# Five log-difference subtractions of a linear attention, moved from VectorE to GpSimd

**Profiler page.** One profiled execution on the slowest core, in us unless ns is written; L12 is line 12 of the kernel. 1 busy time (PEld: TensorE's weight loads), 2 busy tenths in 40 slices (PEclk: granted clock), 3 DMA queues, 4 the chain that ended last, 5 costly groups with the idle time before them and its releaser, 6 DMA issues.

```text
span 2401.6 us, 31246 instructions
## 1 busy us (share of the span) xinstructions
PE 2199.4 (92%) x12918; PEld 1776.4 (74%) x12918; DVE 1054.9 (44%) x1460; ACT 605.6 (25%) x1205; POOL 1189.6 (50%) x660
## 2 busy tenths in 40 slices
PE   6987588689999999998987799999999988999999
PEld 5764487567788888875776578888877767888887
DVE  6775453541363113256799562203244565420220
ACT  2233433321322012121321422102114553210210
POOL 4551000465266666663233156666664334666665
PEclk9997699799999999998898999999999999999999
DMA  5220000232133333321111022333322212333332
GB/s 188 84 88 18 2 4 21 62 96 88 38 95 96 97 97 96 97 88 60 45 53 53 18 67 91 98 97 96 101 91 71 62 53 62 97 96 96 97 96 87
DMA packets 49656, 182.55 MB, mean 76 GB/s; under 512 B 5504, under 2 KB 5632, under 8 KB 49280
## 3 DMA queue, kind: packets, MB, share of 16 engines
q1 hardware_dynamic: 49248, 179.10, 23.9%
q10 hardware_dynamic: 288, 1.77, 0.2%
HBM read 178.75 MB, written 2.10 MB: 75 GB/s over the span
## 4 chain that ended last, share of the span: by engine, by line
PE 80%; DVE 13%; ACT 4%; issue 2%; POOL 1%; DMA 0%; ACTq 0%; DVEq 0%; SPq 0%; POOLq 0%
PE PB L1568 22%; PE PB L1569 21%; PE PB L1571 21%; PE PB L1532 11%; DVE AR L890 5%; ACT AR L418 3%; PE PB L1535 1%; PE PB L1550 1%; PE PB L1625 1%; DVE AR L893 1%; DVE HN L893 1%; DVE AR L897 1%; DVE SM L933 1%; POOL WL L402 1%; DVE SM L1340 1%
## 5 line engine op out<-in xcount | busy, mean ns | idle before, releaser
L1569 PE MATMUL PB<-AR_r,WL 128*128 128x512 f32 (+1 forms) x2496 | 963.8, 388 | 0.0
L400 POOL TENSOR_SCALAR WH<-W 128x1024 fp32r<-128x1024 f32 x328 | 353.5, 1078 | 1174.0 <-PE PB L1571 804.2
L402 POOL TENSOR_TENSOR WL<-W,WH 128x1024 fp32r<-128x1024 f32 x328 | 836.3, 2550 | 27.4
L1571 PE MATMUL PB<-AR_r,WH 128*128 128x512 f32 (+1 forms) x2496 | 606.2, 385 | 0.0
L1569 PEld LDWEIGHTS PB<-AR_r,WL 128*128 128x128 f32 x2496 | 475.2, 190 | 97.6 <-issue 4.8
L1571 PEld LDWEIGHTS PB<-AR_r,WH 128*128 128x128 f32 x2496 | 463.5, 189 | 93.0
L1568 PE MATMUL PB<-HN_r,WH 128*128 128x512 f32 x1256 | 506.9, 404 | 0.6 <-POOL WL L402 0.6
L1568 PE MATMUL PB<-AR_r,WH 128*128 128x512 f32 (+1 forms) x1240 | 471.2, 383 | 12.5 <-ACT AR L418 8.1
L418 ACT ACTIVATE AR<-AR 128x512 f32<-128x512 f32 (+4 forms) x278 | 160.6, 616 | 780.9 <-DVE AR L893 680.3
L1532 PE MATMUL PB<-AR 64*64 64x64 f32 (+4 forms) x4496 | 296.8, 261 | 58.9 <-ACT AR L418 38.0
L1532 PEld LDWEIGHTS PB<-AR 64*64 64x64 f32 (+3 forms) x4496 | 237.6, 160 | 98.5 <-issue 43.4
(11 more groups left out here) (101 smaller groups left out, 1070.2 us busy)
## 6 DMA issues: line engine op xcount, KB each, us to landing
W<-weights_in SPq DMA_DIRECT2D x328, 512.0 KB, 3.6
C<-constants_in SPq DMA_DIRECT2D x1, 2784.0 KB, 16.6
H<-x_in SPq DMA_DIRECT2D x4, 512.0 KB, 6.9
h_out<-H SPq DMA_DIRECT2D x8, 256.0 KB, 4.7
AR<-mem_in ACTq DMA_DIRECT2D x1, 1024.0 KB, 5.1
V<-vectors_in ACTq DMA_DIRECT2D x1, 703.0 KB, 4.4
C<-constants_in SPq DMA_DIRECT2D x1, 68.0 KB, 3.4
```

Source lines behind the costliest of these rows:

```text
L400: pool.tensor_scalar(WH[:, u % 2, :], w, 1.0, 1.0, ALU.mult, ALU.mult).then_inc(sems["w_round"], 1)
L402: pool.tensor_tensor(WL[:, u % 2, :], w, WH[:, u % 2, :].bitcast(F32), ALU.subtract)\
L1569: pe.matmul(out, ll, rh, start=False, stop=False)
L1571: ins = pe.matmul(out, lhs(k)[0], rhs(k)[0], start=False, stop=stop and k == KT - 1)
```

**Old kernel.**

- median of 3 runs: 2406.07 us
- profiled execution, its own time: 2403.41 us
- its span: 2401.6 us
- TensorE (PE) busy: 2199.4 us, 92%
- VectorE (DVE) busy: 1054.9 us, 44%
- ScalarE (ACT) busy: 605.6 us, 25%
- GpSimd (POOL) busy: 1189.6 us, 50%
- L400, GpSimd's rounding, 128x1024, x328: 1078 ns each
- L402, GpSimd's subtraction, 128x1024, x328: 2550 ns each
- chain that ended last: PE 80%, DVE 13%, ACT 4%

**Task.**

```python
def gla_chunked(q, k, v, lg):          # 4 heads, dk 64, dv 128, log gates lg
    b = jnp.cumsum(gc, axis=2)
    diff = b[:, :, :, None, :] - b[:, :, None, :, :]
    decay = jnp.exp(jnp.where(causal[:, :, None], diff, -jnp.inf))
    att = jnp.einsum('bhtd,bhsd,bhtsd->bhts', qc, kc, decay)
    ...
def dsa_attention(q, k, v, iq, ik, iw):
    score = einsum('bths,bth->bts', relu(logits), iwb * IDX_HEADS ** -0.5)
    _, idx = lax.top_k(score, topk)    # the same mixer, another group of heads
    ...
```

**Change tried.** GpSimd makes the differences of levels 3 to 7, each after it has split unit `i_q` + 2l + 9, once `lv_in` has reached 2l-2; VectorE no longer makes them, nor waits for `lv_in` ahead of them. Levels 1 and 2 stay on VectorE, before the loop.

```diff
+        POOL_LEVEL = {2 * l + 9: l for l in range(3, 8)}
...
@@ gpsimd, in the loop over units u, behind the split of unit u
                 pool.tensor_tensor(WL[:, u % 2, :], w, WH[:, u % 2, :].bitcast(F32), ALU.subtract)\
                     .then_inc(sems["w_split"], 1)
+                l = POOL_LEVEL.get(u - UNIT["i_q"])
+                if l is not None:
+                    pool.wait_ge(sems["lv_in"], 2 * l - 2)
+                    g, d = GB.rearrange("p a (g n) -> p (a g) n", n=2 ** l), GE[l % 2].rearrange("p a (g n) -> p (a g) n", n=2 ** l)
+                    s = LEVELS[l]
+                    pool.tensor_tensor(d, g, g[:, :, s - 1:s].to_broadcast([P, 1024 // (2 * s), 2 * s]), ALU.subtract)\
+                        .then_inc(sems["lv_d"], 1)
@@ vector, in the loop over i, behind the products of level l + 1
                         tt(GQE, GQ, GEB, ALU.mult).then_inc(*D.inc("ke_in"))
-                    if l + 3 <= 8:
-                        dve.wait_ge(sems["lv_in"], 2 * l + 2)
-                        if l + 2 > 2:
-                            rel(l + 2, GE[l % 2])
                 if i - 1 in QK_AT:
                     a_scale(QK_AT.index(i - 1))
```

**Predicted.** VectorE was taken to set the pace in the second layer's mixer stage, with TensorE's floor not far below. Terms 0.3, 4.7, 0.4 and 1.2 summed to 6.6 us less, rounded down: 2400.0 us, range 2395.5 to 2404.0.

**After the run.** The edit hardly moved the run time (-0.27%).

The kernel takes 2401.73 us (median of 16 runs, 2394.17 to 2407.31) against 2407.79 us before (16 runs, 2400.54 to 2414.5). The ratio is 0.9973, with a 95% interval of 0.9961 to 0.9985: 6.5 us less (0.0027 x 2407.79), between 3.6 and 9.4. The two medians lie 6.1 us apart.

A forecast was written before the change was run, and what follows sets the result against it.

The forecast's parts named there:

- SBUF-only operations of the two engines hold each other up: Near 1222 us: VectorE's 3.25 us subtraction ran beside GpSimd's split, whose subtraction took 3.19 us against a mean of 2.55.
- GpSimd waits for the gate products, so they run undisturbed: Near 1222 us: GpSimd subtracts before its split starts, so VectorE's two products take some 0.8 us less.
- The subtraction at 1200 us: VectorE's subtraction on the chain of waits: only 0.3 us gained, since a top-k end behind it meets a split anyway.
- 4.7 us at 1222: Gain from removing the 3.25 us subtraction and undisturbed products; key scaling and TensorE's start come 4 to 5 us earlier.
- 0.4 us at 1242 and 1.2 at 1259: Gains from the last two subtractions, 1.23 and 1.22 us; at the first, TensorE's own pace swallows about 0.8.
- GpSimd's added work is free: About 2.5 us each; splits start up to half a microsecond late, about 3 us to spare before TensorE needs them.
- GpSimd's subtraction ahead of the key scaling, the way to the other side: GpSimd takes shared access first, 2.4 us each for four levels, 9.6 lost; kernel 2409 us; chance of slower 0.05.

**Why the prediction was right, and where it missed.**

Some names first. A unit is one projection of 128 output columns, counted here from `i_q`; its split is GpSimd's rounding (L400 before, L401 after) and subtraction of the weights. The stage runs from the split of unit 15 to that of unit 30 and took 155.22 us before and 148.03 after, in one profile each. The key scaling is VectorE's operation behind the products near 1222 us, with level 5's subtraction between them before; TensorE waits for it.

**The outcome and its main cause.** The prediction's sum was 6.6 us less, rounded to 2400.0 us (6.1 less) with a range of 2395.5 to 2404.0. Measured were 6.5 us less by the ratio (interval 3.6 to 9.4), 6.1 by the medians, at 2401.73 us. The main cause is a meeting of two engines that no longer happens. TensorE's idle time in the stage fell by 6.0 us, from 20.77 to 14.77. With level 5's subtraction alone on GpSimd it fell by 4.1, and the key scaling came 4.15 us earlier, as with all five moved (4.14). Of these 4.15 us, 2.9 are not VectorE's work that has gone: with nothing moved and only GpSimd's weight split held until VectorE's operations were done, the two products and the subtraction took 3.60 us instead of 6.48, and the key scaling came 2.89 us earlier. The other 1.3 us is the subtraction itself. With the subtraction cut to 32 columns and the split not held, the key scaling came only 1.05 us earlier, and unit 21 0.6 us.

How much of a saved wait shows in the kernel's time is less certain. With level 5 alone moved the kernel took 2.6 us less (interval 0 to 5.3); with only the split held it was not faster at all. With GpSimd's five subtractions cut short, TensorE's idle time fell by the same 6.0 us and the kernel took 4.1 us less (1.2 to 7.0). That sum and measurement agree to 0.1 us is partly luck, as the terms below missed in both directions.

**"SBUF-only operations of the two engines hold each other up."** Shown. VectorE's top-k operations, which also run beside the splits, keep their 0.43 us; products whose operands all lie in SBUF, 1.1 us each otherwise, wait. In the profile after, an operation with one operand in PSUM took 0.68 us beside a split, the next, with both in SBUF, 2.18, and it ended 0.56 us after the split did. The Trainium skill, SBUF — State Buffer, section "Who interferes with whom", says that a VectorE instruction with two SBUF inputs contends with a GpSimd instruction that reads SBUF; the same page of the Trainium skill, section "SBUF: two separate sides", says that the one that starts first has the port pair shared by the two engines for its whole length. The trace agrees with both.

**"GpSimd waits for the gate products, so they run undisturbed."** Right, and it was the step that mattered. The wait stood in the diff only to protect a buffer, and it turned out to order the two engines. The key scaling was predicted 4 to 5 us earlier and came 4.14 earlier.

**The subtraction at 1200 us: 0.3 us predicted, nothing came.** That a later meeting would swallow it was right, the place was another. VectorE's time was given back 5 us later, not at the end of a top-k: it ran 1.2 us ahead into the next split, and an operation of the rope took 2.18 us instead of 0.93. Behind that operation both kernels are at the same point to 0.02 us. VectorE's timeline after, and the split (GpSimd) that it met:

```profile
1206.37 0.68 DVE L898 TENSOR_TENSOR AR<-PB,C 128x512 f32<-128x512 f32 x1
1206.97 2.18 DVE L898 TENSOR_TENSOR AR<-AR,C 128x512 f32<-128x512 f32 x1
```

```profile
1206.19 2.40 POOL L403 TENSOR_TENSOR WL<-W,WH 128x1024 fp32r<-128x1024 f32 x1
```

**4.7 us at 1222: too much for the wait, and no term for the clock.** The prediction's own parts, 3.25 us for the subtraction and 0.8 for the products, make 4.05; for the rest up to 4.7 it gave no source. TensorE's wait before this start fell by 4.14 us, from 6.45 to 2.31. To unit 21 the whole change gained 6.1 us in its profile, as the next unit ran at full clock where it had been lowered. The windows 1220 to 1240, before and after (stretch, length, PE, PEld, DVE, ACT and POOL busy, PEclk, DMA share, GB/s):

```profile
1220.00:1240.00 20.00, 13.97 (x67) 10.69 (x68) 18.29 (x31) 5.69 (x10) 7.57 (x4) 0.83 0.12 30
```

```profile
1220.00:1240.00 20.00, 17.69 (x93) 13.88 (x92) 19.52 (x35) 5.69 (x10) 10.21 (x6) 1.00 0.18 53
```

With level 5 alone moved, and with GpSimd's five subtractions cut short, the same wait of 2.31 us left a clock of 0.91 in that window, and the gain to unit 21 was 4.45 and 4.46 us. So the extra 1.6 us is not the change's to keep, and 1.5 us of it were lost again between units 26 and 30, where the whole change had a clock of 0.85 against 0.88 before. The Trainium skill, TensorE: Matmul & The Clock Gate, section "What's actually happening", says that a hardware monitor sets the clock by how busy TensorE has been recently; what the traces show is the lower clock behind the longer wait.

**0.4 us at 1242 and 1.2 at 1259: the size nearly right, the place another.** Together 1.6 was forecast. At these places nothing came: units 21 to 25 took 33.45 or 33.46 us in all eight profiles. The gain came out at TensorE's next wait, which ends with ScalarE's activation behind VectorE's work: it fell from 4.32 to 2.46 us, by 1.9. With level 5 alone moved it stayed at 4.32; with levels 3, 4, 6 and 7 moved but level 5 not, it was 2.46. So the parts add up in TensorE's idle time, 4.1 for level 5 and 1.9 for the other four to 6.0 for all five. The lengths of the stage do not (3.9 and 0.6 against 7.2): for the same matmuls TensorE was busy 134.71 us with level 5 alone moved, 135.69 with the other four and 133.26 with all five, with its clock lowered for longer or shorter stretches.

**GpSimd's added work is free.** Right: with its five subtractions cut to a quarter to a third of their time TensorE's idle time in the stage stayed the same (14.79 against 14.77 us). The split behind each starts at most some tenths of a microsecond late, except at level 5, where it starts 3.9 us late (47.29 against 43.41 us from unit 15) and is still done before TensorE needs it.

**GpSimd's subtraction ahead of the key scaling, the way to the other side: it never happened.** At all five levels VectorE's scaling took 0.73 to 0.75 us, as before. GpSimd started about 0.15 us behind it (1223.14 and 1223.29) and ran beside top-k operations, which do not meet it.

**What to carry to other kernels.**

Where two engines share access to memory, the time of an operation in the trace may be mostly another engine's: leave it out of the sum until its undisturbed length has been read from a twin elsewhere (1.23 against 3.25 us here). A wait that makes one engine start its long operations after the other's critical ones can save more than moving work does: 2.9 of 4.1 us of TensorE's idle time at one place here. Look at what each semaphore orders besides the buffer that it protects. Before parts of a change are said not to add up, compare the idle time of the engine that waits and not the length of the stage: here the idle times added up to 0.01 us, while the lengths were off by 2.7 us with the clock.

**What was not expected of the hardware.**

The same code took 53.98 to 58.59 us for the stretch from unit 31 to 32 in different profiles, at mean granted clocks of 0.94 and 0.80, though no kernel had changed it. An earlier untouched stretch of the first layer, from 167.9 to 439.9 us in the profile before, took between 272.0 and 281.1 us. Such swings are as large as the whole gain, so the pair of profiled spans (2401.6 us before and 2402.3 after) says nothing of it; TensorE's idle time in the stage and 16 runs each do.

Holding one split back, with nothing moved, shortened the stage by 1.9 to 2.8 us and yet the kernel was 0.1% slower (interval -0.02 to +0.22%), with 9 of 12 executions at a mean clock of 0.955 to 0.958, where the kernel before had 5 of 35. Between its two profiled executions 3.7 of 10.5 us were lost ahead of the held split. Whether a shift of 3 us in one stage makes later stretches fall to the lower clock more often was not settled.
